# Block ends with an order of steps for each engine, first two weight tiles by row pairs, and a second root from the first one's sums

### What is the reference?

```python
def rms_norm(x, g):
    xf = x.astype(jnp.float32)
    y = xf * lax.rsqrt(jnp.mean(xf * xf, axis=-1, keepdims=True) + EPS)
    return (y * g.astype(jnp.float32)).astype(x.dtype)

# first block
proj = rmsnorm(x, norm_pre[l]) @ w_in[l]
...
mix = jnp.concatenate([y_s, y_d, y_x], axis=-1) @ w_out[l]
x = x + rmsnorm(mix, norm_post[l])
# second block
proj = rms_norm(x, norm_g[l]) @ w_in[l]
...
x = x + y @ w_out[l]
x = rms_norm(x, final_g)          # the end of the second block
# third block
h = rmsnorm_3(h_res, ln_g[l]) * (1.0 + scale[:, None]) + shift[:, None]
p = h @ w_in[l] + b_in[l]
...
h_res = h_res + gate[:, None] * y
return rmsnorm_3(h_res, final_g).astype(out_dtype)
```

### What does the change do?

- `ending` no longer makes one list of pairs; `LAST_COLUMNS` gives, for each end, the order of single steps: W is `wor`, E, Z the squares on ScalarE, V the addition on VectorE, M, S, R the mean, root and reciprocal of the block's own norm, F its final scaling, Q, m, s, d the same for the next block's norm, T a half turn, G and P its gain and low part, a and b the two halves of a ring split, H a row pair of a weight tile.
- The first two weight tiles of each block are done in two passes, each over two row tiles (256 columns), so 96 matmuls of 128x256 take the place of 48 of 128x512. The first pass stands among the turns of the later row tiles. The same is done at the start of the kernel, where row tile 2's square also goes from VectorE to ScalarE.
- In block 2, VectorE adds the row into a work tile and then multiplies it by `final_g` into X; ScalarE squares both. The next norm's root is computed from the sums of the second squares and the square of the first root. The turn multiplies the unscaled rows with an identity that holds both roots, and the final scaling waits for the turn.
- The third slot of `wor`'s weights is split ahead of the last full `wo` step.

```diff
+LAST_COLUMNS = {
+    2: """W00 W10 W01 W11 E0 V0 M0 S0 R0 F0 W20 E1 V1 Q0 M1 W21 S1 m0 R1 s0 F1 W30 E2 d0 Q1 V2 M2 T00 S2 m1 R2 s1 F2 G00 W31
+          P00 a00 Q2 T01 d1 E3 m2 b00 G01 V3 T10 M3 P01 G10 T11 P10 s2 G11 d2 P11 T20 S3 a01 a10 T21 a11 R3 b01 F3 H00 b10 Q3
+          b11 m3 s3 G20 d3 P20 T30 G21 P21 T31 G30 H10 P30 G31 P31 H01 H11""",
+    3: """W00 W10 W01 W11 V0 E0 Z0 M0 S0 R0 m0 W20 V1 s0 E1 d0 Z1 M1 S1 R1 m1 T00 s1 d1 G00 T10 P00 T01 G10 W21 F0 G01 P10 W30
+          P01 V2 W31 E2 Z2 M2 S2 R2 m2 a00 T11 V3 s2 E3 d2 G11 M3 b00 T20 P11 T21 S3 a01 a10 b01 F1 F2 a11 H00 Z3 R3 b10 G20
+          m3 b11 s3 G21 d3 P20 T30 G30 P21 T31 P30 H10 G31 F3 P31 H01 H11""",
+    None: """W00 W10 W01 W11 V0 E0 M0 S0 R0 F0 W20 V1 E1 M1 S1 R1 F1 W21 W30 V2 E2 M2 S2 R2 F2 W31 V3 E3 M3 S3 R3 F3"""}
...
-    script = [("x_rstd", 0), ("x_turn", 0), ("x_rstd", 1), ("x_turn", 1), ("x_parts", 0), ("x_rstd", 2), ("x_turn", 2),
-              ("x_rstd", 3), ("x_turn", 3), ("b1_tables", 0), ("x_parts", 1), ("x_parts", 2), ("x_parts", 3), ("ss_0", 0)]
+    script = [("x_rstd", 0), ("x_turn", 0), ("x_sq", 2), ("x_rstd", 1), ("x_turn", 1), ("x_rstd", 2), ("x_parts", 0), ("x_turn", 2),
+              ("x_rstd", 3), ("x_parts", 1), ("split", ut[0], 0), ("split", ut[0], 1), ("pair", ut[0], 0), ("x_turn", 3),
+              ("b1_tables", 0), ("x_parts", 2), ("split", ut[1], 0), ("split", ut[1], 1), ("pair", ut[1], 0), ("x_parts", 3),
+              ("ss_0", 0), ("pair", ut[0], 1), ("pair", ut[1], 1)]
...
-        xs = X[:, tt, c]
-        nc.vector.tensor_tensor(xs, ps(st, tt)[:, 0:c.stop - c.start], xs, ALU.add).then_inc(bk.free_sem(st, tt), 1)
+        nc.vector.tensor_tensor(whole, ps(st, tt)[:, 0:c.stop - c.start], X[:, tt, c], ALU.add).then_inc(bk.free_sem(st, tt), 1)
+        vec.wait_ge(*bk.released(st, tt))
+        nc.vector.tensor_tensor(X[:, tt, c], whole, fg[:, c], ALU.mult).then_inc(s_scaled, 1)
...
-        vec.wait_ge(s_fg, 16)
-        nc.vector.scalar_tensor_tensor(X[:, tt, :], X[:, tt, :], K.rstd_out[:, tt:tt + 1], fg[:, :], ALU.mult,
-                                       ALU.mult).then_inc(K.x_done, 1)
+        vec.wait_ge(*bk.filled(("norm", 3, tt), KT // 4 - 1))
+        nc.vector.tensor_scalar(X[:, tt, :], X[:, tt, :], K.rstd_out[:, tt:tt + 1], None, ALU.mult).then_inc(K.x_done, 1)
...
+                out = K.rstd_out[:, tt:tt + 1]
+                vec.wait_ge(s_sq, K.square_no["second", ("wor", 2), tt])
+                L(nc.vector.tensor_reduce(r, K.sq_2[:, tt:tt + 1, :], AX.X, ALU.add))
+                L(nc.vector.tensor_scalar(K.out_squared[:, tt:tt + 1], out, out, 1.0 / D, ALU.mult, ALU.mult))
+                L.settle()
+                nc.vector.tensor_scalar(r, r, K.out_squared[:, tt:tt + 1], EPS, ALU.mult, ALU.add).then_inc(s_bms, 1)
...
+                    nc.vector.tensor_scalar(scale, K.ident[:, :], r, out, ALU.mult, ALU.mult).then_inc(s_hn, 1)
...
+        for blk in blocks:
+            K.split_at[("wor", blk, 0, 0), 2] = ("wo", blk, 3)
...
+                elif st[0] == "pair":
+                    _, st, pair = st
+                    t = K.tiles[st]
...
+                    for sub in range(subs):
+                        pe.wait_ge(s_lo, split_no[st, sub] + 1)
+                        hi, lo = slot_view[st, sub](ring_hi), slot_view[st, sub](ring_lo)
+                        for j in range(per):
+                            kk = sub * per + j
+                            if t["by_pair"]:
+                                t["by_pair"](pe, kk, pair)
+                            for n, (wp, ap) in enumerate(((hi, t["act"]), (hi, t["lo"]), (lo, t["act"]))):
+                                mm = nc.tensor.matmul(K.ps(st)[0:t["w"], 2 * pair * P:2 * (pair + 1) * P], lhsT=wp[:, j, :],
+                                                      rhs=row_pair(ap, kk, pair), start=pair == 0 and kk == 0 and n == 0,
+                                                      stop=pair == 1 and kk == t["kt"] - 1 and n == 2, skip_group_check=True)
+                        if pair == 1 and sub < subs - 1:
+                            mm.then_inc(part_used, 1)
```

More of the change, by code:

```diff
@@ L526, in pe_m_turn, with first_tile_waits @@
         turn_rows(pe, st, mem_rows[:, tt, :], diag[:, tt, :])
-    def first_tile_waits(pe, kk):
+    def first_tile_waits(pe, kk, pair):
         if kk % 4 == 0:
-            for tt in range(TT):
+            for tt in (2 * pair, 2 * pair + 1):
                 pe.wait_ge(*bk.released(("x_turn", tt), kk // 4))
@@ L722, in act_tile, with act_x_sq @@
         ins.then_inc(bk.free_sem(st), 1)
-    x_square = [0, 3]
+    x_square = [0, 2, 3]
+    def act_x_sq(act, L, st):
+        tt = st[1]
+        act.wait_ge(K.s_x[tt], 16)
+        nc.scalar.activation(sq_act, X[:, tt, :], ACT.Square, accum_out=K.rstd[:, tt:tt + 1]).then_inc(K.s_ss, 1)
     def act_x_rstd(act, L, st):
@@ L728, in act_x_rstd @@
         r1 = K.rstd[:, tt:tt + 1]
-        if tt in x_square:
+        if tt in (0, 3):
             act.wait_ge(K.s_x[tt], 16)
@@ L1289, in glu_waits @@
         pe.wait_ge(s_clo, kk + 1)
-    K.tiles[ut[0]]["by_k"], K.tiles[glu[0]]["by_k"] = first_tile_waits, glu_waits
+    K.tiles[ut[0]]["by_pair"], K.tiles[glu[0]]["by_k"] = first_tile_waits, glu_waits
     K.stage("pool", b1_tables=pool_tables, tile1=pool_tile, sp_a=pool_sp_a, sp_b=pool_sp_b,
@@ L1378, in block2 @@
     K.after_norm(script[-1], 2)
+    K.paired_tiles[2] = [script[-1], ("tile", 2, "gk", 0)]
     heads = []
@@ L1679, in vec_wo_row, with act_square_whole, act_square_scaled, act_wo_row @@
             vec.wait_ge(s_back, 16 * TT)
+            vec.wait_ge(s_fg, 16)
+        whole = K.work[:, tt * NC:tt * NC + c.stop - c.start]
+        if st[0:3] != ("wo", 2, 0):
+            vec.wait_ge(K.s_sq, K.square_no["first", ("wo", 2, st[2] - 1 if st[0] == "wo" else 3), tt])
         vec.wait_ge(*bk.filled(st, tt))
-        xs = X[:, tt, c]
-        nc.vector.tensor_tensor(xs, ps(st, tt)[:, 0:c.stop - c.start], xs, ALU.add).then_inc(bk.free_sem(st, tt), 1)
-    K.act_wo_row[2], K.vec_wo_row[2] = K.act_wo_square, vec_wo_row
+        nc.vector.tensor_tensor(whole, ps(st, tt)[:, 0:c.stop - c.start], X[:, tt, c], ALU.add).then_inc(bk.free_sem(st, tt), 1)
+        vec.wait_ge(*bk.released(st, tt))
+        nc.vector.tensor_tensor(X[:, tt, c], whole, fg[:, c], ALU.mult).then_inc(s_scaled, 1)
+    K.vec_wo_row[2] = vec_wo_row
+    def act_square_whole(act, st, tt):
+        act.wait_ge(*bk.released(st, tt))
+        c = wo_columns(st)
+        K.act_square(act, st, tt, K.work[:, tt * NC:tt * NC + c.stop - c.start])
+    def act_square_scaled(act, st, tt):
+        act.wait_ge(s_scaled, TT * (st[2] if st[0] == "wo" else 4) + tt + 1)
+        K.act_square(act, st, tt, X[:, tt, wo_columns(st)], second=True)
+    def act_wo_row(act, st, tt):
+        act_square_whole(act, st, tt)
+        act_square_scaled(act, st, tt)
+    K.act_wo_row[2], K.act_row_square[2], K.act_row_square_2[2] = act_wo_row, act_square_whole, act_square_scaled
     def vec_final(vec, L, st):
         tt = st[2]
-        vec.wait_ge(s_fg, 16)
-        nc.vector.scalar_tensor_tensor(X[:, tt, :], X[:, tt, :], K.rstd_out[:, tt:tt + 1], fg[:, :], ALU.mult,
-                                       ALU.mult).then_inc(K.x_done, 1)
+        vec.wait_ge(*bk.filled(("norm", 3, tt), KT // 4 - 1))
+        nc.vector.tensor_scalar(X[:, tt, :], X[:, tt, :], K.rstd_out[:, tt:tt + 1], None, ALU.mult).then_inc(K.x_done, 1)
     K.sq_junk[2] = K.hn[:, 1, :].rearrange("p (a c) -> p a c", c=NC)
@@ L1913, in block3 @@
     K.after_norm(script[-1], 3)
+    K.paired_tiles[3] = [script[-1], ("tile", 3, "kvc", 0)]
     NZ, MZ = [tile("nz", i) for i in range(8)], [tile("mz", i) for i in range(8)]
@@ L2937, in tile @@
         self.tiles[st] = dict(srcs=srcs, mode=mode, w=w, act=act, n=n, kt=kt, bias=bias, after=list(after),
-                              releases=releases, lo=lo, per=SLOT // max(w, P), lo_from=lo_from, full=full, pool="P", by_k=None)
+                              releases=releases, lo=lo, per=SLOT // max(w, P), lo_from=lo_from, full=full, pool="P", by_k=None, by_pair=None)
     def rounded(self, name, *dims):
@@ L2976, in build @@
         K.sq = K.sb("square_sums", TT, SUMS)
+        K.sq_2 = K.work[:, 4 * D:4 * D + TT * SUMS].rearrange("p (t n) -> p t n", n=SUMS)
+        K.out_squared = K.work[:, 4 * D + TT * SUMS:4 * D + TT * SUMS + TT]
         K.rstd_out = K.sb("rstd_out", TT)
@@ L3004, in build, with act_square @@
         squared = [0]
-        def act_square(act, st, tt, src):
+        def act_square(act, st, tt, src, second=False):
             i = squared[0]
             n = st[2] if st[0] == "wo" else SUMS - 1
+            sums = K.sq_2 if second else K.sq
             if i >= 4:
@@ L3012, in act_square @@
             nc.scalar.activation(K.sq_junk[st[1]][:, i % 4, 0:src.shape[1]], src, ACT.Square,
-                                 accum_out=K.sq[:, tt, n:n + 1]).then_inc(s_sq, 1)
```

(123 more changed lines are left out.)

51 lines of the change are left out of this document (23 added, 28 removed).

### Where does the old version spend its time?

How to read it: one execution, slowest core, us unless ns; L and a number is a source line. 1 busy time by engine, 2 the same in 40 slices (tenths; PEclk the granted TensorE clock), 3 DMA queues, 4 the chain that set the end, 5 groups by cost and what they waited for, 6 DMA issues and landing times.

```text
span 3014.2 us, 38444 instructions
## 1 busy us (share of the span) xinstructions
PE 2935.6 (97%) x15620; PEld 2409.0 (80%) x15620; DVE 1423.8 (47%) x2498; ACT 1047.2 (35%) x1771; POOL 302.1 (10%) x530
## 2 busy tenths in 40 slices
PE   7999999999998999999999998999999999999998
PEld 6788877888887888888887896877777776777788
DVE  5466734435335554455454234235444543443534
ACT  5223233454235333222222235235344442232322
POOL 5345144100000000000010000000000000000000
PEclk9999999999999999999999999999999999999999
DMA  7466455324325544456564334432232222222323
GB/s 188 113 172 116 122 119 121 97 84 165 98 91 164 149 139 141 143 165 195 177 187 170 98 96 99 102 88 70 68 74 70 64 78 70 63 63 76 127 98 112
DMA packets 446287, 349.15 MB, mean 116 GB/s; under 512 B 72352, under 2 KB 402272, under 8 KB 441888
## 3 DMA queue, kind: packets, MB, share of 16 engines
q1 hardware_dynamic: 412688, 241.86, 28.6%
q0 software_dynamic: 33424, 104.84, 12.0%
HBM read 322.78 MB, written 22.81 MB: 115 GB/s over the span
## 4 chain that ended last, share of the span: by engine, by line
PE 92%; DVE 4%; ACT 3%; issue 1%; DMA 0%; DVEq 0%; SPq 0%; ACTq 0%
PE bank L3307 57%; PE bank L3346 15%; PE bank L3317 4%; PE bank L3369 1%; PE bank L2195 1%; PE bank L2246 1%; PE bank L2222 1%; PE bank L2267 1%; PE bank L2306 1%; PE bank L597 1%; PE bank L592 1%; PE bank L661 1%; PE bank L2162 1%; PE bank L2324 1%; PE bank L562 0%
## 5 line engine op out<-in xcount | busy, mean ns | idle before, releaser
L3453 DVE TENSOR_TENSOR ring_parts<-ring,ring_hi 128x1024 fp32r<-128x1024 f32 (+1 forms) x420 | 505.4, 1217 | 757.0 <-ACT ring_hi L3414 752.9
L3307 PE MATMUL bank<-A_parts,ring_hi 128*128 128x512 f32 (+1 forms) x1616 | 655.2, 405 | 10.2 <-DVE work_parts L3447 4.8
L3414 ACT ACTIVATE ring_hi<-ring 128x1024 fp32r<-128x1024 f32 (+1 forms) x420 | 436.5, 1049 | 609.3 <-DMA ring<-in_w_in 320.0
L3307 PE MATMUL bank<-A_parts,ring_parts 128*128 128x512 f32 (+1 forms) x1616 | 636.8, 394 | 0.0
L3307 PE MATMUL bank<-X_parts,ring_hi 128*128 128x512 f32 (+1 forms) x1424 | 559.0, 393 | 0.0
L3307 PE MATMUL bank<-B_parts,ring_hi 128*128 128x512 f32 (+1 forms) x1272 | 502.9, 395 | 2.7 <-DVE X_parts L3447 2.7
L3307 PEld LDWEIGHTS bank<-A_parts,ring_hi 128*128 128x128 f32 (+1 forms) x1616 | 306.6, 190 | 85.0 <-issue 21.7
L3307 PEld LDWEIGHTS bank<-A_parts,ring_parts 128*128 128x128 f32 (+1 forms) x1616 | 306.4, 190 | 70.6 <-issue 0.6
L3307 PEld LDWEIGHTS bank<-X_parts,ring_hi 128*128 128x128 f32 (+1 forms) x1424 | 268.4, 188 | 57.0 <-issue 2.0
L3307 PE MATMUL bank<-B_parts,ring_parts 128*128 128x512 f32 (+1 forms) x784 | 306.1, 390 | 0.0
L3307 PEld LDWEIGHTS bank<-B_parts,ring_hi 128*128 128x128 f32 (+1 forms) x1272 | 239.2, 188 | 58.9 <-issue 9.7
(11 more groups left out here) (515 smaller groups left out, 3611.2 us busy)
## 6 DMA issues: line engine op xcount, KB each, us to landing
ring<-in_w_in SPq DMA_DIRECT2D x288, 512.0 KB, 3.8
ring<-in_w_out SPq DMA_DIRECT2D x96, 512.0 KB, 3.6
work<-in_w_ada POOLq DMA_DIRECT2D x96, 512.0 KB, 4.9
ring<-in_w_in SPq DMA_DIRECT2D x48, 256.0 KB, 3.7
ring<-in_w_mem_kv SPq DMA_DIRECT2D x16, 512.0 KB, 4.3
x_keep<-X POOLq DMA_DIRECT2D x8, 1024.0 KB, 4.1
X<-x_keep POOLq DMA_DIRECT2D x8, 1024.0 KB, 9.9
X<-in_x SPq DMA_DIRECT2D x4, 1024.0 KB, 9.8
```

Of the source, the lines that this page charges most:

```text
L3307: mm = nc.tensor.matmul(K.ps(st)[0:w, 0:t["n"]], lhsT=wp[:, j, :], rhs=columns(ap, kk), start=first, stop=end)
L3414: nc.scalar.activation(slot_view[key](ring_hi), slot_view[key](ring), ACT.Copy).then_inc(s_hi, 1)
L3453: nc.vector.tensor_tensor(slot_view[key](ring_lo), slot_view[key](ring), slot_view[key](ring_hi), ALU.subtract).then_inc(s_lo, 1)
```

### How fast was the old version?

| | |
|---|---|
| time, median of 3 runs | 3016.85 us (3011.67 to 3018.85) |
| profiled execution, its own time | 3016.02 us |
| its span | 3014.2 us |
| TensorE matmul busy | 2935.6 us, 97% |
| VectorE, ScalarE busy | 1423.8 us, 1047.2 us |
| mean granted TensorE clock | 0.981 of full speed |
| granted clock, 0 to 60 us | 0.94 |
| granted clock, 884.5 to 956 us (end of block 1) | 0.93, matmul busy 61.56 of 71.50 us |
| granted clock, 1779 to 1856.5 us (end of block 2) | 0.91, matmul busy 62.62 of 77.50 us |
| granted clock, 2984 to 3014 us (end of block 3) | 0.89, matmul busy 20.41 of 30.00 us |
| from one 128x512 matmul's start to the next (at 49 us) | 0.23 us |
| from one 128x256 matmul's start to the next (at 2986 us) | 0.12 us |

### What did the forecast say?

The prediction took TensorE, busy for 97% of the span, to set the time through its idle stretches, clock and own work. From 3016.85 us it took 17 us idle and 4 us clock, added 3 us work: 2999 us, range 2989 to 3011.

### What happened to the run time?

Change in run time: -1.1%.

The changed kernel takes 2982.55 us (median of 4 runs, 2979.76 to 2985.48) beside 3017.01 us before: 34.5 us less, ratio 0.9889 with a 95% interval of 0.9877 to 0.9902. The forecast was 2999 us (2989 to 3011): the right way, and about half of the size.

A forecast was written before the change was run, and what follows sets the result against it.

The forecast's parts named there:

- 17 and 1 us: Whole kernel: some 17 us of TensorE's idle time removed, of 29 us that could be taken; clock 4 us less 3 us work.
- 4 us of clock: Ends of blocks 1 and 2: shorter waits raise TensorE's clock and give back 2 us at each end.
- 3 us of pair tiles: Six paired weight tiles: 96 matmul starts at 0.12 us for 48 at 0.23 us cost 0.5 us a tile.
- idle time left at each end: Ends of blocks 1 and 2: first passes need two row tiles' gains, leaving TensorE 5 us idle each; 2 us elsewhere.
- the shorter chain of block 2's end: End of block 2: root from the first one's sums removes a final scaling and full-width square before each turn; no separate size.
- The feared late loads of the third tiles: Rival: pair tiles hold all ring slots, loads about 3 us late at three places; about 3020 us; outcome "same" 0.20.

### Why the prediction had the direction right and the size too small

- **Main cause.** At the two inner block ends TensorE had waited for chains of short steps on VectorE and ScalarE. The change shortens one chain and gives TensorE other needed work to do while it waits. TensorE's idle time there (the stretch less its matmul busy time) fell from 9.9 to 3.2 us (block 1) and from 14.9 to 1.8 us (block 2), the matmuls that had run at a lowered clock behind the waits ran at full clock, all but one turn, and the two stretches fell by 9.9 and 18.2 us: 28.1 of the 30.5 us between the two profiled spans. The other 2.4 us lie at the end of block 3, where a wait of 2.2 us for a split of the last columns is gone. No one part makes it alone: with the first pair passes moved behind all turns the kernel took 2991.2 us, with the second root made by a square again and that end's steps in the order of block 1's end 2990.6 us, with the old order and the passes behind the turns 3000.0 us, against 2982.6 us with everything and 3016.8 us before.

- **What bounds the kernel.** The prediction said that only TensorE's idle time, its clock and its own work count. This held: over the whole run VectorE's and ScalarE's busy time even rose a little (1423.8 to 1426.9 us and 1047.2 to 1051.2 us), while TensorE's idle time fell by 22.3 us and its busy time by 8.2 us, together the 30.5 us of the spans. The sum had 17 and 1 us for these two (4 us of clock less 3 us of pair tiles), so both terms were too small, by 5 and 7 us.

- **The step that failed: idle time left at each end.** The prediction let the first pass wait for ScalarE's gains of two row tiles: it took 506 ns, the mean duration of one gain, times 32 gains, as 16 us of ScalarE against 15 us of work for TensorE, and so left 5 us idle at each end. Both numbers were wrong. Consecutive gains overlap: the row that gave 506 ns also gave 11.7 us busy for its 32 gains, 0.37 us each, and the changed kernel's timeline of ScalarE at the end of block 2 shows it:

```profile
1785.15 5.69 ACT L3524 ACTIVATE B<-bank,par 128x128 f32<-128x128 f32 x16 [0.90 <-DVE par L2553]
1790.64 2.99 ACT L3524 ACTIVATE work<-bank,par 128x128 f32<-128x128 f32 x8
...
1799.38 2.88 ACT L3524 ACTIVATE work<-bank,par 128x128 f32<-128x128 f32 x8
...
1803.40 1.06 ACT L3530 ACTIVATE ring_hi<-ring 128x1024 fp32r<-128x1024 f32 x1 [0.59 <-DMA ring<-in_w_in]
```

  Sixteen gains take 5.69 us, and the next one starts 5.49 us after the first, 0.34 us for each; the 32 ahead of the first pair pass take 11.6 us (5.69 + 2.99 + 2.88). And TensorE had 20 us of work for that time, not 15: from the first turn to the first pass 20.5 us go by with 0.72 us idle. What was left idle was 3.2 us at the end of block 1 and 1.8 us at that of block 2, and hardly any of it stood where the prediction had put it: 4.4 of these 5.0 us were waits of turns for a row scale, and the first passes waited 0.26 us at most. Over the whole run the idle time fell by 22.3 us where 17 us were forecast. The Trainium skill ("Perfetto Trace Analysis", section "Optimizing Scalar/DVE Operations") says of the fixed data-access overhead of such an instruction that its profiled latency is about twice the engine-busy time, since half of it overlaps with the next instruction. The trace agrees that records overlap; for whole instructions the record is 505 ns and the distance of starts 343 ns, a ratio of 1.5.

- **The second step that was too small: the clock.** The prediction gave 2 us back at each end, from one slow turn of 6.56 us; the 3.74 us that it sets beside it is that of the turn at 901.20 us, which the rows it names don't show. These rows of the kernel before show a turn that did not wait and two more slow ones, at the end of block 2:

```profile
917.03 3.84 PE L3273 MATMUL bank<-work,X 128*128 128x128 f32 x32
...
1815.75 5.47 PE L3273 MATMUL bank<-work,X 128*128 128x128 f32 x32 [3.19 <-DVE work L3050]
1825.65 5.47 PE L3273 MATMUL bank<-work,X 128*128 128x128 f32 x32 [4.43 <-DVE work L3050]
```

  The granted clock was 1.00 in the first, the 2.4 GHz level, and 0.69 in each of the others, so part of these ran at the 1.2 GHz level; in the 6.56 us turn that the prediction read it was 0.56. By rows, the matmuls behind the waits lost 2.7 us (a turn of 6.56 instead of 3.84 us) and 1.6 us (a first weight tile of 12.6 instead of 11.0 us) at the end of block 1, and 1.6 us at each of two turns and 1.9 us at the first tile (13.0 for 11.1 us) at the end of block 2: 9.4 us in all. After the change one slow turn is left, 5.26 us, so that some 8 us came back, twice the forecast. TensorE's busy time at the two ends, with four pair tiles that cost 1.6 us in it, fell by 8.3 us: 5.0 us in the turns, 1.8 us in the first two weight tiles and 1.5 us in the last columns. That last part was in no term of the sum; their waits for splits are gone, and no run took it apart further. The Trainium skill ("TensorE: Matmul & The Clock Gate", section "Part 1: The HAM clock gate") holds that the lowered clock is the default and activity releases it; the granted clock agrees, 0.92 with 14.9 us idle and 1.00 with 1.8 us idle in the same stretch.

- **The clock alone is worth little.** With identity products put into the waits of the kernel before, the turns behind them took 3.7 to 4.1 us, close to full speed, and the time was 3014.75 us against 3016.78 us, no change that the interval shows, though it leaves room for 4.2 us. At the end of block 1 some 3.5 us came through. At the end of block 2 nothing did: there the last turn ran 1.7 us faster, but ScalarE's gains behind it took 8.5 us as before; and the products before the other slow turn held it up by some 4 us, so that this end is no clean test. That slow matmuls never count without the chain that made the wait is not shown.

- **The second root.** The prediction had the shorter chain of block 2's end as a help, without a price. Undone together with that end's order of steps it costs 8.0 us: two waits of 3.29 and 4.21 us for row scales return, and the first turn starts 20.2 us after the last columns' start where it started at 14.4 us, because the other order puts more of the last columns ahead of it. The idle time left was then 7.7 us (71.70 - 63.96), more than the 5 us forecast; with the short chain and its order it was 1.8 us. The root alone was not tried.

- **The costs.** A pair tile takes 11.4 us (two passes of 5.7) where a whole one took 11.0 to 11.1, so about 2.4 us for six tiles; 3 us were forecast. The feared late loads of the third tiles, some 3 us, hardly came: behind the pair tiles of the two block ends no third tile waited for its splits, at the start of the kernel one waited 0.6 us.

- **Left open.** At the start the changed kernel reaches the first turn of the memory rows at 68.04 us instead of 70.35, but both traces reach block 1's last columns at 884.5 us. Over the six profiles of this study that moment lies between 881.9 and 887.4 us, so one trace can't show whether the 2.3 us last. The medians' 34.5 us and the spans' 30.5 us differ by 4 us, which is within the same spread. Nor was the order of the steps tried alone, with the old handling of everything else; between the run with the old order and that with the new one, both with the passes behind the turns, lie 8.9 us by the medians and 4.7 us in the two stretches.

### What carries over to other kernels?

When an engine that sets the time waits for chains on idle engines, find work that needs only part of what the chain makes, and put it into the wait; here passes over two of four row tiles did it, and shortening the chain and filling the wait helped each other. To tell how long an engine needs for many small instructions, take the group's busy time or the distance of their starts, not count times mean duration. Before keeping the clock up with work that nobody needs, look whether a chain on another engine stands behind the slow instructions, and whether that work would itself stand in front of what is needed; here it brought no gain that the interval shows.

### What did the runs show of the hardware?

ScalarE's 128x128 gains out of a bank have records of 505 to 542 ns but follow each other every 0.34 us (16 starts in 5.49 us). TensorE's turns of a row tile took 3.84 us behind a wait of 0.69 us and 5.26 us behind one of 3.23 us in the changed kernel, and 6.44 us behind one of 6.65 us with the pair passes moved; the wait's length alone doesn't order them, as with the old order one took 5.32 us behind a wait of 6.22 us. Products which nobody reads kept the granted clock at 1.00 at the end of block 1, the 2.4 GHz level, and some 3.5 us came through there; over the whole kernel they bought no time that the interval shows.
